# An encoder layer on eight cores: V tiles in one row, small loads as one, gate biases by matmul

## What was changed

The first six tiles of V (j = 0 to 5) are computed one after the other, and gate 0, the branches and the queries come after them, with tiles 6 and 7 between; x's tiles 1 to 4 are loaded right behind the block of V, 5 and 6 behind the two blocks of gate 0, 7 behind branch 1. The splits of the blocks from qa 1 on stand one or two steps earlier relative to PE's work. `prepare` stands just ahead of `qturn 0`, no longer between V's last tile and the second query block. Masks, lambdas, sinks and `subln_g` come as one tensor of 128 rows of 1124 bytes. The six biases are loaded once as 6 rows of 2 KB, split into high and low parts (rows 0 to 5 and 64 to 69 of `bias_parts`), and added by one matmul of 512 columns for each gate, whose stationary operand is a column of `pick` repeated 128 times; `gbias`, POOL's six loads and the DVE additions are gone, and tanh reads PSUM itself. The steps 0 to 8 of `down` write two pieces of 512 columns, where it was one of 512 and two of 256; the last two write the three pieces as before, and what the first nine summed of columns 512 to 1023 is added to `x1_kept` by DVE ahead of them (`partial`). In the first FFN step a `lo` stands behind `x1turn` 2 and 3.

```diff
@@ -155,7 +156,7 @@
             leave(("branch", u))
 
         def open_gate(u):
-            do(("gbias", u), ("sigmoid", u))
+            do(("sigmoid", u))
...
@@ -175,49 +176,51 @@
                 if w == 2 and part:
                     take(("v", 0))
                     splits(1)
+                    do(("x", 1))
                 do(("conv", w, part))
                 leave((name, part))
-        do(("x", 1))
+            if w == 1:
+                do(("bias",))
+        do(("x", 2))
         value_tiles(0, 0, 1)
-        do(("x", 2))
+        do(("x", 3))
         value_tiles(0, 1, 2)
-        do(("x", 3))
+        do(("x", 4))
+        value_tiles(0, 2, 3)
+        do(("x", 5))
         take(("gate", 0, 0))
-        splits(1)
-        value_tiles(0, 2, 3)
+        value_tiles(0, 3, 4)
+        splits(1)
+        take(("gate", 0, 1))
+        value_tiles(0, 4, 5)
+        splits(1)
+        do(("x", 6))
+        take(("branch", 0))
+        value_tiles(0, 5, 6)
+        splits(1)
         do(("gate", 0, 0))
         leave(("gate", 0, 0))
-        take(("gate", 0, 1))
-        splits(1)
-        do(("x", 4))
-        value_tiles(0, 3, 4)
+        take(("branch", 1))
+        splits(1)
         do(("gate", 0, 1))
         leave(("gate", 0, 1))
-        take(("branch", 0))
-        splits(1)
+        take(("qa", 0))
         open_gate(0)
-        do(("x", 5))
-        value_tiles(0, 4, 5)
+        splits(1)
         do(("branch", 0))
         leave(("branch", 0))
-        take(("branch", 1))
-        splits(1)
-        do(("merge", 0), ("x", 6))
-        value_tiles(0, 5, 6)
+        take(("qa", 1))
+        do(("merge", 0), ("x", 7))
+        value_tiles(0, 6, 7)
+        splits(1)
         do(("branch", 1))
         leave(("branch", 1))
-        take(("qa", 0))
-        splits(1)
-        do(("bkeep", 1), ("x", 7))
-        value_tiles(0, 6, 7)
-        do(("q", 0, 0))
+        splits(1)
+        do(("bkeep", 1), ("q", 0, 0))
         leave(("qa", 0))
-        take(("qa", 1))
         splits(1)
         value_tiles(0, 7, 8)
         leave(("v", 0))
-        splits(1)
-        do(("prepare",))
         for w, part in ((0, 1), (1, 0), (1, 1)):
             name = ("qa", "qb")[w]
             if w:
@@ -231,7 +234,7 @@
             if part:
                 do(("qkeep", w))
             splits(1)
-        do(("qturn", 0))
+        do(("prepare",), ("qturn", 0))
         take(("kva",))
         do(("kva",), ("qturn", 1))
         leave(("kva",))
...
@@ -347,8 +347,9 @@
 
         take(("ffn", 0, 0))
         do(("ffn", 0, 0, 0))
+        do(("x1turn", 2), ("x1turn", 3))
         los(1)
-        do(("x1turn", 2), ("x1turn", 3), ("ffn", 0, 0, 1))
+        do(("ffn", 0, 0, 1))
         leave(("ffn", 0, 0))
         his(1)
         los(1)
@@ -378,6 +379,7 @@
                 los(1)
             if i == FF_STEPS - 1:
                 do(("sqrt",))
+        do(("partial",))
 
         last = range(FF_STEPS - 2, FF_STEPS)
         for i in last:
...
         def down_sums(piece):
-            return (pair[3][:, halves(0)], pair[3][:, HALF:HALF + QUARTER], pair[0][:, 0:QUARTER])[piece]
+            return (pair[3][:, halves(0)], pair[0][:, HALF:HALF + QUARTER], pair[0][:, 0:QUARTER])[piece]
...
+                    sp.dma_start(bias_in[0:len(UNITS), :], gate_bias).then_inc(bias_landed, 16)
                 elif b == AT["v", 0]:
-                    for j in range(1, 4):
+                    for j in range(1, 5):
                         load_x(j)
                 elif b in X_BEHIND:
-                    load_x(4 + X_BEHIND.index(b))
-                elif b == AT["qa", 0]:
-                    sp.dma_start(hidden_in[:, :], hidden.partition_broadcast(PART)).then_inc(hidden_landed, 16)
-                    sp.dma_start(lam_in[:, :, :].rearrange("p a b -> p (a b)"), lambdas.partition_broadcast(PART))\
-                      .then_inc(small_landed, 16)
-                    sp.dma_start(sink_in[:, :], sink.partition_broadcast(PART)).then_inc(small_landed, 16)
-                    sp.dma_start(gain_in[:, :], subln_g).then_inc(small_landed, 16)
+                    load_x(5 + X_BEHIND.index(b))
+                    if b == AT["branch", 1]:
+                        sp.dma_start(small_in[:, :], small).then_inc(small_landed, 16)
...
-            pool.wait_ge(x_landed[3], 16)
-            for u in range(len(UNITS)):
-                if u:
-
-                    pool.wait_ge(gate_biased, max(1, u - 1))
-                pool.dma_start(unit_bias[u % 2][:, :], gate_bias[u:u + 1, :].partition_broadcast(PART))\
-                    .then_inc(bias_landed[u % 2], 16)
...
+                elif k == "bias":
+
+                    act.wait_ge(bias_landed, 16)
+                    act.wait_ge(made, MADE)
+                    act.activation(bias_parts[0:len(UNITS), :], bias_in[0:len(UNITS), :], ACT.Copy).then_inc(bias_hi_made, 1)
...
-                    act.wait_ge(prepared, 2)
+                    act.wait_ge(prepared, PREPARED)
...
-                    act.wait_ge(gate_biased, u + 1)
-                    act.activation(sig[u % 3][:, :], sig[u % 3][:, :], ACT.Tanh, scale=0.5).then_inc(gated, 1)
+                    act.wait_ge(block_used, used(("gate", u, 1)))
+                    if u == 1:
+
+                        act.wait_ge(q_turned, 3)
+                    if u >= 3:
+
+                        act.wait_ge(half_merged, u - 2)
+                    act.activation(sig[u % 3][:, :], gate_sums, ACT.Tanh, scale=0.5).then_inc(gated, 1)
...
+                elif k == "bias":
+                    dve.wait_ge(made, MADE)
+                    dve.tensor_tensor(pick[:, :], ident[:, 0:len(UNITS)], ident[:, HEAD:HEAD + len(UNITS)], ALU.add)\
+                       .then_inc(bias_lo_made, 1)
+                    dve.wait_ge(bias_hi_made, 1)
+                    low_rows = slice(HEAD, HEAD + len(UNITS))
+                    dve.tensor_tensor(bias_parts[low_rows, :], bias_in[0:len(UNITS), :], f32(bias_parts[0:len(UNITS), :]),
+                                      ALU.subtract).then_inc(bias_lo_made, 1)
                 elif k == "prepare":
                     dve.wait_ge(made, 2)
...
-                    dve.tensor_tensor(sig[u % 3][:, :], gate_sums, unit_bias[u % 2][:, :], ALU.add)\
-                       .then_inc(gate_biased, 1)
...
+                elif k == "partial":
+
+                    dve.wait_ge(x1_scaled, 1)
+                    dve.wait_ge(block_used, used(("down", FF_STEPS - 3)))
+                    dve.tensor_tensor(x1_kept[:, halves(1)], x1_kept[:, halves(1)], pair[3][:, halves(1)], ALU.add)\
+                       .then_inc(half_kept, 1)
...
+                        pe.wait_ge(bias_lo_made, 2)
+                    if part == 0:
+
+                        pe.matmul(gate_sums, pick[:, u:u + 1].to_broadcast([PART, PART]), bias_parts[:, :], start=True, stop=False)
                     own_rows(("gate", u, part), gate_sums, x_hi[:, 0], x_lo[:, 0], range(4 * part, 4 * part + 4),
-                             part == 0, part == 1).then_inc(block_used, 1)
+                             False, part == 1).then_inc(block_used, 1)
...
-                    for piece in pieces:
+                    whole = i < FF_STEPS - 2
+                    for piece in range(2) if whole else pieces:
+                        out_cols = halves(piece) if whole else piece_columns(piece)
+                        first = i in ((0, FF_STEPS - 2) if piece else (0,))
+                        last = i in ((FF_STEPS - 3, FF_STEPS - 1) if piece else (FF_STEPS - 1,))
                         for n in range(2):
-                            cols = slice(WIDTH * n + piece_columns(piece).start, WIDTH * n + piece_columns(piece).stop)
-                            ins = three(down_sums(piece), h_hi[i % 3][:, n, :], h_lo[i % 3][:, n, :], w_high[:, cols],
-                                        w_low[:, cols], i == n == 0, i == FF_STEPS - 1 and n == 1)
+                            cols = slice(WIDTH * n + out_cols.start, WIDTH * n + out_cols.stop)
+                            ins = three(pair[3][:, out_cols] if whole else down_sums(piece), h_hi[i % 3][:, n, :],
+                                        h_lo[i % 3][:, n, :], w_high[:, cols], w_low[:, cols], first and n == 0,
+                                        last and n == 1)
                         if i == FF_STEPS - 1:
                             ins.then_inc(down_summed, 1)
-                    if i < FF_STEPS - 1 and piece == len(PIECES) - 1:
+                    if i < FF_STEPS - 1 and (whole or piece == len(PIECES) - 1):
```

More of the change, by code:

```diff
@@ L505, in build_program @@
         sig = [put(f"sig{n}", [PART, HALF]) for n in range(3)]
-        unit_bias = [put(f"unit_bias{n}", [PART, HALF]) for n in range(2)]
+        bias_parts = put("bias_parts", [PART, HALF], F32R)
+        bias_in = over("bias_in", sig_at + 2 * 4 * HALF, [len(UNITS), HALF])
+        pick = put("pick", [PART, len(UNITS)], F32R)
         merged = put("merged", [PART, WIDTH])
```

(6 more changed lines are left out.)

68 lines of the change are left out of this document (28 added, 40 removed).

## The program it belongs to

```python
proj = x @ w_in[l]
qa, ka, va, qb, kb, vb, cb, cc, cu = jnp.split(proj, SPLIT_POINTS, axis=-1)
y_a = window_sink_attention(qa, ka, va, sink[l])
y_b = differential_attention(qb, kb, vb, lam, subln_g[l], lambda_init)
y_c = short_gated_conv(cb, cc, cu, conv_w[l])
gates = jax.nn.sigmoid(x @ w_gate[l] + b_gate[l]).reshape(bsz, s_len, N_BRANCH, D_MODEL)
merged = (gates[:, :, 0] * (y_a @ w_branch[l, 0])
          + gates[:, :, 1] * (y_b @ w_branch[l, 1])
          + gates[:, :, 2] * (y_c @ w_branch[l, 2]))
x = layer_norm(ALPHA * x + merged @ w_out[l], ln1_g[l], ln1_b[l])
gate, up = jnp.split(x @ w_ffn_in[l], 2, axis=-1)
x = layer_norm(ALPHA * x + (jax.nn.silu(gate) * up) @ w_ffn_down[l], ln2_g[l], ln2_b[l])
```

## The kernel as it stood

| | us |
|---|---|
| median of 2 runs (345.52 and 361.23) | 353.37 |
| the profiled execution | 345.79 |
| its span on the slowest core (core 6) | 344.0 |
| spans of the other cores | 340.1 to 342.7 |
| PE, DVE, ACT busy on core 6 | 323.0, 238.4, 197.4 |

### One profiled run, no edit

How to read it: one execution, slowest core, us unless ns; L and a number is a source line. 1 busy time by engine, 2 the same in 40 slices (tenths; PEclk the granted TensorE clock), 3 DMA queues, 4 the chain that set the end, 5 groups by cost and what they waited for, 6 DMA issues and landing times.

```text
span 344.0 us, 4812 instructions; the slowest of 8 cores (340.1 to 344.0 us)
## 1 busy us (share of the span) xinstructions
PE 323.0 (94%) x1906; PEld 281.3 (82%) x1906; DVE 238.4 (69%) x326; ACT 197.4 (57%) x290; POOL 6.7 (2%) x19
## 2 busy tenths in 40 slices
PE   5999799966999999999999999999899999999992
PEld 5999789955988887888889998888688888888881
DVE  0145657457396267977893535998999988888866
ACT  1204646345649335374864555858797777777620
POOL 2000001000000000000000001000000000000000
PEclk9999999998999999999999999999999999999998
DMA  7999998799620333332658848999999999999501
GB/s 173 352 335 342 334 259 216 230 351 368 216 116 0 124 152 122 122 131 39 231 190 225 259 168 295 299 334 343 340 337 329 339 346 345 340 344 343 177 0 61
DMA packets 13606, 82.78 MB, mean 241 GB/s; under 512 B 2064, under 2 KB 2192, under 8 KB 4752
## 3 DMA queue, kind: packets, MB, share of 16 engines
q1 hardware_dynamic: 13104, 80.90, 69.5%
q0 software_dynamic: 480, 1.57, 2.8%
HBM read 81.95 MB, written 0.52 MB: 240 GB/s over the span
## 4 chain that ended last, share of the span: by engine, by line
PE 75%; DMA 14%; DVE 7%; ACT 2%; issue 1%; POOLq 0%; SPq 0%; POOL 0%; DVEq 0%; ACTq 0%
PE pair L1340 22%; PE pair L1342 22%; PE pair L1341 22%; DMA raw<-weights 14%; PE pair L1368 3%; DVE w_lo L1112 3%; PE pair L1546 2%; PE pair L1391 1%; PE pair L1517 1%; PE pair L1480 1%; ACT w_hi L885 1%; PE pair L1523 1%; DVE x_lo L1118 1%; ACT x_hi L890 1%; DVE y L1093 0%
## 5 line engine op out<-in xcount | busy, mean ns | idle before, releaser
L1112 DVE TENSOR_TENSOR w_lo<-raw,w_hi 128x1024 fp32r<-128x1024 f32 (+1 forms) x130 | 149.7, 1204 | 39.5 <-ACT w_hi L885 39.5
L885 ACT ACTIVATE w_hi<-raw 128x1024 fp32r<-128x1024 f32 (+1 forms) x130 | 127.7, 1038 | 17.3 <-PE pair L1342 10.1
L1340 PE MATMUL pair<-w_hi,x_hi 128*128 128x512 f32 (+1 forms) x280 | 98.3, 351 | 8.4 <-DVE w_lo L1112 6.5
L1341 PE MATMUL pair<-w_lo,x_hi 128*128 128x512 f32 (+1 forms) x280 | 96.1, 343 | 0.0
L1342 PE MATMUL pair<-w_hi,x_lo 128*128 128x512 f32 (+1 forms) x280 | 96.1, 343 | 0.0
L1340 PEld LDWEIGHTS pair<-w_hi,x_hi 128*128 128x128 f32 x280 | 53.5, 191 | 16.5 <-DVE w_lo L1112 6.7
L1342 PEld LDWEIGHTS pair<-w_hi,x_lo 128*128 128x128 f32 x280 | 53.5, 191 | 6.4
L1341 PEld LDWEIGHTS pair<-w_lo,x_hi 128*128 128x128 f32 x280 | 53.6, 191 | 5.4
L1340 PE MATMUL pair<-x_hi,w_hi 128*128 128x512 f32 (+1 forms) x80 | 29.9, 373 | 0.0
L1342 PE MATMUL pair<-x_hi,w_lo 128*128 128x512 f32 (+1 forms) x80 | 29.5, 368 | 0.0
L1341 PE MATMUL pair<-x_lo,w_hi 128*128 128x512 f32 (+1 forms) x80 | 29.5, 368 | 0.0
(11 more groups left out here) (166 smaller groups left out, 353.9 us busy)
## 6 DMA issues: line engine op xcount, KB each, us to landing
raw<-weights SPq DMA_DIRECT2D x69, 1024.0 KB, 11.5
x_raw<-x_all SPq DMA_DIRECT2D x7, 512.0 KB, 21.9
norm_in<-norms SPq DMA_DIRECT2D x4, 512.0 KB, 11.2
unit_bias<-gate_bias POOLq DMA_DIRECT2D x6, 256.0 KB, 8.7
raw<-weights SPq DMA_DIRECT2D x2, 512.0 KB, 7.7
xc<-x_conv SPq DMA_DIRECT2D x1, 520.0 KB, 3.4
x_res<-x_own SPq DMA_DIRECT2D x1, 512.0 KB, 7.2
out<-y SPq DMA_DIRECT2D x2, 256.0 KB, 2.2
```

What stands on the lines that cost most here:

```text
L885: act.activation(hi[:, cols], raw[slot(b)][:, cols], ACT.Copy).then_inc(split_hi, 1)
L1112: dve.tensor_tensor(w_lo[slot(b)][:, cols], raw[slot(b)][:, cols], f32(hi[:, cols]), ALU.subtract)\
L1340: pe.matmul(sums, stat_hi, mov_hi, start=first, stop=False)
L1341: pe.matmul(sums, stat_hi, mov_lo, start=False, stop=False)
```

## Measured

The edit saved 2.0% of the run time.

Eleven runs of the changed kernel have a median of **338.56 us** (337.47 to 382.26), ten of the kernel before beside them 345.50 (344.22 to 361.23): a ratio of **0.9799**, with an interval of 0.9776 to 0.9821. The forecast was 338.6, in a range of 335.8 to 344.2. The gain is 2.0%, and the interval lies on both sides of the 2% line. The profiled execution took 338.07 us.

A forecast was written before the change was run, and what follows sets the result against it. PE, busy 94% of the span, was taken as the bound, with time to be had between 35 and 86 us. 336.0 + 0.3 + 1.1 - 0.6 = 336.8, plus 1.8 around the span, gave 338.6 us, range 335.8 to 344.2.

The forecast's parts named there:

- the 2% line: Whole time: 2% below 345.79 is 338.9 us, some 2% being distinguishable from no change; chance of faster 0.54, within 0.43.
- V's row and the order: V's second tile to the turning of the queries: PE without waits, slowest core's span 344.0 to 336.0, a gain of 8.0 us.
- the 0.3 us added for x's second tile: V's second tile: x's low part may come late on cores whose loads come later, so 0.3 us was added.
- The ring: Gate 0's buffers come free later: qa 1 issued at about 51.2, landing about 10 us later, with 14.3 us available.
- the case of a slower kernel: Second query block: qa 1 landing 27.0 us after issue starts it 12.7 us late, 351.3 us in all; chance 0.05.
- The causes: PE's long waits before 86 us: qa 1 landing late behind four small loads, and `prepare`'s 3.10 us wait holding up splits.
- What they cost is the late landing, already counted: Small loads and POOL's bias loads: PE itself never waited for them, so their removal got no separate term.
- Rival (a): Ahead of the query copies and `ka_t`: `prepare`'s wait moves, doesn't go; at worst 6.2 us more, 344.8; chance 0.12.
- Bias matmuls: Gates on PE: five more matmuls at 0.228 us each, +1.1 us, up to +2.1 with a slow stationary operand.
- The joins: `down`: 9 x 6 pairs of 256-column matmuls become one of 512, saving 0.012 us each, -0.6 us in all.
- The rule of the Trainium skill: `down`: an isolated matmul takes N / 2.4 + 2.5 ns, so all joined matmuls would save 0.14 us; not used.
- The slowest core: Whole span: core 7 replaces core 6 as slowest, 336.0 us from the new order, 336.8 with all terms.

## Afterwards

### Why the prediction came out right, step by step

- **V's row and the order.** V to the turning: 45.15 us measured, 7.57 less, and the turning at 77.80 on core 7, where 77.8 was forecast. So close a hit is luck: V started 0.3 us later there than before (32.34), and the stretch was 0.3 shorter than forecast. On core 6 it came at 77.01 (76.4 forecast), as V started at 31.86 in place of 30.94. No wait for x's tiles: the 0.3 us added for x's second tile was not there.
- **The ring.** qa 1 was issued at 52 to 53 us (51.2 forecast) and landed 6.4 to 7.9 us later (10 forecast), and waits of ACT for a block ahead of the turning were 1.24 us at most: the case of a slower kernel did not occur.
- **The causes.** Here the prediction was half wrong. "What they cost is the late landing, already counted" put part of the gain down to the merged loads. They are not needed for it on B: with the old ones and the new order PE has no wait either, and the wait for qa 1 stood on only three cores of one trace. Likewise the place of `prepare`: it removes 2.65 us by itself in the old order, and nothing in the new one. The sum was read off the idle time of PE, whatever caused it, and so did not suffer.
- **Rival (a), the wait of `prepare` moves**: it does move, 3.10 us at 83.63, and costs nothing, as the prediction's reasons against it had it: PE has the keys of A to do.
- **Bias matmuls** +1.1 (five behind the first copy): turning to `down` grew by 1.02 us on A, and went down by 1.06 to 1.08 on B without them. Tanh, whose time the prediction left as it was, takes 596 ns from PSUM, 624 from SBUF.
- **The joins** -0.6: measured -0.83 us, 0.015 for each of 54. The size of the term was off by 0.2, on the side of its upper bound. The matmuls' own starts give 0.6 (0.011 for a join), and what the other 0.2 are wasn't found. The rule of the Trainium skill that stands beside this term in the prediction, 0.14 us in all, is out by the trace at the full clock.
- **The slowest core.** Forecast was core 7 with 336.8; it came to 335.8: 0.3 without the x wait, 0.1 and 0.2 on biases and joins, and 0.4 at the very end, from `down`'s last matmul on (7.55 before, 7.13 after). Slowest was core 0 with 336.0, whose FFN took 0.65 us more than the others', 0.37 of it the wait shown above. The execution was 2.07 us longer than that span, not 1.8, and the median 0.5 above this execution. That the 338.6 is met so closely is luck: 0.8 us too much in the span and 0.8 us too little outside it cancel.

### What to carry to other kernels

Idle time of the bounding engine, read core by core, gives the gain of a new order well; which of several causes has to be mended for it must be tried by single edits, since one that makes the splits lead by 3 us covers late loads and a serial step alike. Here one moved step, `prepare`, already gave most of what the whole order gave on B. Give small work back to engines that idle (additions on DVE) before putting it on a full PE: five bias matmuls cost 1.05 us, the same work beside it nothing behind the turning. And a gain in us holds for the chip that it was measured on: the same two kernels differ by 6.9 us on one chip and 3.2 on another, likely most of it because the old order idled less there, and perhaps in part through the clock.

### What the runs showed of the hardware

- Chips differ in the clock they grant the same kernel at full PE: 0.99 over the span on A, 0.91 to 0.92 on B, 0.93 to 0.96 for before on C. On B it is 0.82 from 250 to 300 us, evenly.
- A wait of PE costs more than its length, but not by a fixed amount: on A 5.36 us of waits and 2.2 of slow restarts came out together. Behind the same wait of 2.3 to 2.7 us six cores lost 1.7 us more, at a granted clock of 0.68 on core 6, and two cores 0.1 to 0.2; in the kernel before on C three cores of eight lost 1.5 to 1.7 there.
- At the full clock a matmul of 512 columns costs 0.227 us, 0.014 above its columns at 2.4 GHz; at a granted clock of 0.82 it costs 0.263, nothing above its columns at that clock.
- The issue of one load of 4 bytes for each of 128 partitions held SP's queue 5.5 us on B (6.97 on A); with 1124 bytes for each, all in one, it was this (changed kernel on A, core 6):

```profile
29.62 1.16 SPq L821 DMA_DIRECT2D small_in<-small  x1
```
